# Odd layer of a two-block network: seven projections beside each convolution, and a new order of the weights, the spill and the spectra

## The diff under test

Before, the projections stood in three places (before the first inverse, before the second, after it). Now there is a list for each convolution: one after the transposes ("first"), three beside the product m = 0 ("during"), two beside the product m = 1 ("between") and one after the second inverse ("last"); `o_v` 4 to 7 and several `o_z` move to other convolutions. VectorE's product is a generator of three pieces (with `Tc` first, then `T`), and it drains one projection after each piece; the `q` parts are split in the order 0, 2, 1, 3. `o_v` 4 to 7 go to tiles of `x`, `o_z` 4 to 7 to `hy_v`; the multiplication with `z` is a step of its own (`times_z`). The four drains of the inverse stand before the four multiplications with `xs`. TensorE's ring of banks has 4 instead of 3. The DMA queue puts the weights past `o_v0` and the first spectrum ahead of the spill, no longer lets VectorE wait for the spill before the first `o_v`, and loads the weights past `o_z7` before it waits for the barrier "odd". The plan of the chunks follows the new lists.

```diff
+        first, during, between, last = Kernel.FILLS[k]
+        for name, t in first:
+            dense(name, (t,))
+        transforms("hyc", "dft_f", P, half, order, 0)
+        transforms("hyc", "dft_f", P, half, order, 1)
+        for name, t in during:
+            dense(name, (t,))
+        transforms("hyi", "dft_i", 2 * P, half, order, 0)
+        for name, t in between:
+            dense(name, (t,))
+        transforms("hyi", "dft_i", 2 * P, half, order, 1)
+        for name, t in last:
+            dense(name, (t,))
     dense("o_out")
     return plan
...
+    FILLS = (((("o_x1", 0),), (("o_x1", 1), ("o_x1", 2), ("o_x1", 3)), (("o_x2", 0), ("o_x2", 1)), (("o_x2", 2),)),
+             ((("o_x2", 3),), (("o_v", 4), ("o_v", 5), ("o_v", 6)), (("o_v", 7), ("o_z", 0)), (("o_z", 1),)),
+             ((("o_z", 2),), (("o_x1", 4), ("o_x1", 5), ("o_x1", 6)), (("o_x1", 7), ("o_z", 3)), (("o_x2", 4),)),
+             ((("o_x2", 5),), (("o_x2", 6), ("o_x2", 7), ("o_z", 4)), (("o_z", 5), ("o_z", 6)), (("o_z", 7),)))
+    def odd_v(self, t):
+        return self.hy_v[:, t, :] if t < 4 else self.x[:, t, :]
+    def odd_z(self, t):
+        return self.x[:, t, :] if t < 4 else self.hy_v[:, t - 4, :]
+    def odd_tile(self, name, t):
+        return {"o_v": self.odd_v, "o_z": self.odd_z, "o_x1": lambda t: self.hy_x1[:, t % 4, :],
...
         on, landed = self.ev.on, self.ev.landed
+        self.loads_past(sp, "o_v0")
+        def spectrum(half, order, m):
+            sp.wait_ge(*on(f"spec_stored{m}", 4 * order + 2 * half + 1))
+            sp.dma(self.hy_g[:, :, :], self.dram["spectra"][order, half, m]).then_inc(*landed("hy_g_in", half, order, m))
+        self.behind_barrier(sp, "odd_in")
+        spectrum(0, 0, 0)
         sp.dma(self.dram["x_spill"], self.x[:, :, :]).then_inc(*landed("x_spilled", "odd"))
+        for k, (half, order) in enumerate(self.work):
+            _, during, between, _ = self.FILLS[k]
+            self.loads_past(sp, "%s%d" % during[0])
+            sp.wait_ge(*on("hy_sg", half, order, 0))
+            sp.wait_ge(*on("hy_gs", half, order, 0))
+            spectrum(half, order, 1)
+            self.loads_past(sp, "%s%d" % between[0])
+            if k < 3:
+                sp.wait_ge(*on("hy_sg", half, order, 1))
+                sp.wait_ge(*on("hy_gs", half, order, 1))
+                spectrum(*self.work[k + 1], 0)
+        self.loads_past(sp, "o_z7")
...
-        self.ring, self.ring_at = (1, 2, 3), 0
+        self.ring, self.ring_at = (0, 1, 2, 3), 0
...
                 last.then_inc(*done("psum_full", use))
+            for f in first:
+                fill(*f)
             for m in range(2):
                 for cs in range(2):
                     self.transform_pe(pe, f"hyc_{half}_{order}_{m}", cs, self.u_parts, lambda k: ("dve_drain", ("hy_u", half, order, k)))
+            for f in during:
+                fill(*f)
+            inverse(half, order, 0)
+            for f in between:
+                fill(*f)
+            inverse(half, order, 1)
+            for f in last_:
+                fill(*f)
...
-        v.wait_ge(*on("x_spilled", "odd"))
...
+        def pointwise(half, order, m):
+            key, U = (half, order, m), self.hy_U[m]
+            re, s_, gr, gs = U[:, 0:2, :], U[:, 2:4, :], spec[:, 0:2, :], spec[:, 2:4, :]
+            v.wait_ge(*on("hy_g_in", *key))
+            v.wait_ge(*on("dve_drain", (f"hyc_{half}_{order}_{m}", 1, 0)))
+            if m or before:
+                v.wait_ge(*on("hy_q_lo", *((half, order, 0) if m else (*before, 1)), 3))
+            for i in range(2):
+                last = v.tt(Tc[i], U[:, 2 + i, :], spec[:, 2 + i, :], ALU.mult)
+            last.then_inc(*done("hy_tc", *key))
+            v.tt(T[:, :, :], re, gr, ALU.mult).then_inc(*done("hy_t", *key))
+            v.wait_ge(*on("hy_t", *key))
+            v.tt(re, re, gs, ALU.mult).then_inc(*done("hy_gs", *key))
+            for i in range(2):
+                last = v.tt(T[:, i, :], T[:, i, :], Tc[i], ALU.subtract)
+            last.then_inc(*done("hy_t", *key, "real"))
+            yield
+            v.wait_ge(*on("hy_t", *key, "real"))
+            v.tt(Tc[0], T[:, 0, :], T[:, 1, :], ALU.add).then_inc(*done("hy_q", *key, 0))
+            v.tt(Tc[1], T[:, 0, :], T[:, 1, :], ALU.subtract).then_inc(*done("hy_q", *key, 2))
+            v.wait_ge(*on("hy_sg", *key))
+            v.tt(re, re, s_, ALU.add)
+            v.settle()
+            v.tt(U[:, 2, :], U[:, 0, :], U[:, 1, :], ALU.subtract).then_inc(*done("hy_q", *key, 1))
+            v.tt(U[:, 3, :], U[:, 0, :], U[:, 1, :], ALU.add).then_inc(*done("hy_q", *key, 3))
+            yield
+            for i, src in ((0, Tc[0]), (2, Tc[1]), (1, U[:, 2, :]), (3, U[:, 3, :])):
+                v.wait_ge(*on("hy_q_hi", *key, i))
+                v.tt(q_lo[:, i, :], src, q_hi[:, i, :].bitcast(F32), ALU.subtract).then_inc(*done("hy_q_lo", *key, i))
+            yield
+        def times_z(t):
+            v.wait_ge(*on("act_drain", f"o_z{t}"))
+            v.wait_ge(*on("hy_new", t // 4, 1, t % 4))
+            v.tt(self.x[:, t, :], self.odd_z(t), self.odd_v(t), ALU.mult).then_inc(*done("hy_out", t))
...
+            fill(*first[0])
...
+            work = pointwise(half, order, 0)
+            for f in during:
+                next(work)
+                fill(*f)
+            self.lo_upto(v, f"hyi_{half}_{order}_0")
+            work = pointwise(half, order, 1)
+            next(work)
+            for f in between:
+                next(work)
+                fill(*f)
+            self.lo_upto(v, f"hyi_{half}_{order}_1")
+            if k == 2:
+                for t in range(4):
+                    times_z(t)
             before = (half, order)
+            fills, xs = ("o_x2", self.hy_x2) if order else ("o_x1", self.hy_x1)
             ev = lambda ap: ap.rearrange("p (a two) -> p two a", two=2)
             for c in range(4):
+                t = 4 * half + c
+                v_ = self.odd_v(t)
                 v.wait_ge(*on("psum_full", (f"hyi_{half}_{order}_1",)))
+                v.wait_ge(*(on("hy_new", half, 0, c) if order else on("dve_drain", f"o_v{t}")))
+                v.stt(ev(v_), ev(v_), self.col("skip", order * 8 + t), self.banks[4 + c].rearrange("p (two a) -> p two a", two=2),
+                      ALU.mult, ALU.add).then_inc(*done("dve_drain", ("hy_acc", half, order, c)))
+            for c in range(4):
+                t = 4 * half + c
+                v_ = self.odd_v(t)
+                v.wait_ge(*on("dve_drain", ("hy_acc", half, order, c)))
+                v.wait_ge(*on("dve_drain", f"{fills}{t}"))
+                v.tt(v_, v_, xs[:, c, :], ALU.mult).then_inc(*done("hy_new", half, order, c))
+            fill(*last_[0])
         for t in range(KT):
+            if t >= 4:
+                times_z(t)
+            self.split_dve(v, "o_out", t, self.x[:, t, :])
...
+            if name == "o_z":
+                a.wait_ge(*(on("x_spilled", "odd") if t < 4 else on("hy_out", t - 4)))
+                a.act(o, self.bank(use), ACT.Silu).then_inc(*done("act_drain", use))
+                return
+            if name == "o_v" and t >= 4:
+                a.wait_ge(*on("x_spilled", "odd"))
+            elif t >= 4:
+                a.wait_ge(*on("hy_new", 0, int(name[-1]) - 1, t % 4))
...
+            fill(*during[0])
+            q_high(half, order, 0)
+            fill(*during[1])
+            fill(*during[2])
+            self.hi_upto(a, f"hyi_{half}_{order}_0")
+            q_high(half, order, 1)
+            for f in between:
+                fill(*f)
+            self.hi_upto(a, f"hyi_{half}_{order}_1")
+            fill(*last_[0])
             before = (half, order)
-        a.wait_ge(*on("psum_full", "o_z7"))
         for t in range(KT):
-            a.wait_ge(*on("hy_new", t // 4, 1, t % 4))
```

More of the change, by code:

```diff
@@ L413, in dense @@
     def dense(name, tiles=None, tag=""):
-        for m in tiles or range(d[name].shape[0]):
+        for m in range(d[name].shape[0]) if tiles is None else tiles:
             plan.append((f"{name}{tag}{m}", d[name][m], d[name].shape[2], P, False))
@@ L445, in plan_chunks @@
     dense("e_out")
[L446 to L457, removed]
+    dense("o_v", range(4))
+    for k, (half, order) in enumerate(itertools.product(range(2), range(2))):
+        first, during, between, last = Kernel.FILLS[k]
[11 more added lines that the diff above has]
+            dense(name, (t,))
     dense("o_out")
@@ L2772, in butterfly_dve @@
         v.last.then_inc(*done("dve_drain", use))
-    FILLS = ((("o_x1", (0, 1, 2, 3)), ("o_x2", (0, 1)), ("o_x2", (2, 3))), (("o_z", (0, 1)), ("o_z", (2,)), ("o_z", (3,))))
+    FILLS = (((("o_x1", 0),), (("o_x1", 1), ("o_x1", 2), ("o_x1", 3)), (("o_x2", 0), ("o_x2", 1)), (("o_x2", 2),)),
[8 more added lines that the diff above has]
+        return {"o_v": self.odd_v, "o_z": self.odd_z, "o_x1": lambda t: self.hy_x1[:, t % 4, :],
+                "o_x2": lambda t: self.hy_x2[:, t % 4, :]}[name](t)
```

(152 more changed lines are left out.)

## The computation

```python
def long_conv(u, h_fwd, h_bwd, skip):
    ...  # by FFT: u * h_fwd + reversed(reversed(u) * h_bwd) + u * skip

def hyena_layer(s, cvec, norm_g, mod_w, mod_b, w_in, conv_w, ..., skip, w_out):
    h, gate = adaln_in(s, cvec, norm_g, mod_w, mod_b)
    p = h @ w_in                                  # 4 x 1024 columns: v, x1, x2, z
    u = dwconv(p[..., :3 * HY_W], conv_w)         # 3 taps along the positions
    v, x1, x2 = jnp.split(u, 3, axis=-1)
    filt = hyena_filters(...)
    z = x1 * long_conv(v, filt[:, 0, 0], filt[:, 0, 1], skip[0])
    y = x2 * long_conv(z, filt[:, 1, 0], filt[:, 1, 1], skip[1])
    return s + gate * ((y * jax.nn.silu(p[..., 3 * HY_W:])) @ w_out)
```

## Where the time went without the edit

| what | value |
|---|---|
| median of the timed runs | 3623.01 us |
| profiled execution, its own time | 3624.95 us |
| span of the profiled execution | 3623.2 us |
| TensorE busy in the span | 3240.8 us (89%) |
| VectorE / ScalarE / GpSimd busy | 53% / 33% / 7% |
| TensorE's waits from 3140 us to the end, for hy_v from its first writer / hy_U in all | 4.0 / 8.8 us |
| VectorE, split of one weight chunk (`w_lo`), mean in the layer | 1254 ns |
| VectorE, one of the two conv pieces that drain a projection, mean | 750 ns |

### One profiled run, no edit

The page is one execution under the profiler, slowest core; times in us unless marked ns, Lnnn a source line. Parts: engine busy times, 40 slices in busy tenths (PEclk is TensorE's granted clock), DMA queues, the critical chain, the costliest instruction groups (busy, mean ns, idle before and its releaser), DMA issues.

```text
span 3623.2 us, 37172 instructions
## 1 busy us (share of the span) xinstructions
PE 3240.8 (89%) x15078; PEld 2533.6 (70%) x15078; DVE 1925.9 (53%) x2644; ACT 1194.5 (33%) x1779; POOL 245.7 (7%) x203
## 2 busy tenths in 40 slices
PE   7999998999999899997799999699889899777776
PEld 5787866788776688873468887676578886566665
DVE  5545566554553443436567564425554443466664
ACT  4323343332331222233332223435533233222222
POOL 1000100000010000000000001000011210000000
PEclk9999999999999999997899999899989899788988
DMA  3333322243332232320035452321100002222222
GB/s 117 119 106 114 103 82 76 77 127 103 121 117 64 72 103 82 105 91 1 12 116 178 164 182 75 123 70 56 48 11 1 1 1 83 83 91 76 87 76 87
DMA packets 87025, 307.87 MB, mean 85 GB/s; under 512 B 8743, under 2 KB 22567, under 8 KB 84552
## 3 DMA queue, kind: packets, MB, share of 16 engines
q1 hardware_dynamic: 86856, 305.50, 26.0%
HBM read 290.79 MB, written 14.68 MB: 84 GB/s over the span
## 4 chain that ended last, share of the span: by engine, by line
PE 53%; DVE 11%; ACT 4%; issue 2%; DMA 1%; POOL 0%; DVEq 0%; POOLq 0%; SPq 0%; ACTq 0%
PE bank L322 51%; PE bank L325 2%; DVE x_tiles L331 1%; DVE hy_U L331 1%; DVE hy_T L331 1%; DVE w_lo L331 1%; ACT h_hi L328 1%; DVE tmp L339 1%; DVE hy_q_lo L331 1%; DVE rms L345 0%; ACT tmp L328 0%; DMA hy_g<-spectra 0%; ACT L328 0%; ACT w_hi L328 0%; DVE rstd L345 0%
## 5 line engine op out<-in xcount | busy, mean ns | idle before, releaser
L322 PE MATMUL bank<-h_lo,w_hi 128*128 128x512 f32 x2504 | 1036.0, 414 | 115.4 <-DVE w_lo L331 71.0
L322 PE MATMUL bank<-h_hi,w_hi 128*128 128x512 f32 x2504 | 1011.9, 404 | 0.0
L322 PE MATMUL bank<-h_hi,w_lo 128*128 128x512 f32 x2504 | 1010.6, 404 | 0.0
L322 PEld LDWEIGHTS bank<-h_lo,w_hi 128*128 128x128 f32 x2504 | 482.4, 193 | 303.6 <-issue 111.2
L331 DVE TENSOR_TENSOR w_lo<-w_raw,w_hi 128x1024 fp32r<-128x1024 f32 (+1 forms) x426 | 549.9, 1301 | 265.0 <-ACT w_hi L328 257.4
L322 PEld LDWEIGHTS bank<-h_hi,w_lo 128*128 128x128 f32 x2504 | 483.1, 193 | 119.3
L322 PEld LDWEIGHTS bank<-h_hi,w_hi 128*128 128x128 f32 x2504 | 484.0, 193 | 113.3 <-issue 4.1
L328 ACT ACTIVATE w_hi<-w_raw 128x1024 fp32r<-128x1024 f32 (+1 forms) x426 | 459.0, 1093 | 223.0 <-PE bank L322 143.5
L331 DVE TENSOR_TENSOR tmp<-bank,rstd 128x512 f32<-128x512 f32 x96 | 66.2, 690 | 316.9 <-PE bank L322 316.9
L328 ACT ACTIVATE x_tiles<-bank 128x512 f32<-128x512 f32 x208 | 124.0, 597 | 273.9 <-PE bank L322 145.1
L331 POOL TENSOR_TENSOR rms<-rms,square 128x512 f32<-128x512 f32 x63 | 81.3, 1290 | 1394.2 <-ACT square L328 1394.2
(11 more groups left out here) (369 smaller groups left out, 4379.8 us busy)
## 6 DMA issues: line engine op xcount, KB each, us to landing
w_raw<-in_ffn_gate SPq DMA_DIRECT2D x88, 512.0 KB, 4.4
w_raw<-in_ffn_up SPq DMA_DIRECT2D x88, 512.0 KB, 3.7
w_raw<-in_ffn_down SPq DMA_DIRECT2D x64, 704.0 KB, 4.2
w_raw<-in_dft_f SPq DMA_DIRECT2D x24, 512.0 KB, 3.7
w_raw<-in_e_mod SPq DMA_DIRECT2D x24, 512.0 KB, 3.6
w_raw<-in_o_mod SPq DMA_DIRECT2D x24, 512.0 KB, 3.7
w_raw<-in_e_na SPq DMA_DIRECT2D x20, 512.0 KB, 3.6
w_raw<-in_e_dn SPq DMA_DIRECT2D x20, 512.0 KB, 3.6
```

The source lines that it names most:

```text
L322: return self.issue(lambda e: e.matmul(out, lhs, rhs, start=start, stop=stop, **kw))
```

## A guess before measuring

TensorE was taken to set the end, waiting for VectorE. Saved waits 33, clock 12 and start 10, less 2 at the end, made 53 us: likeliest 3570 us, range 3542 to 3594.

## Measured

Run time went down by 1.5%.

The changed kernel takes 3567.21 us (median; 3565.33 to 3569.03), the kernel before on the same chip 3623.52 us: ratio 0.9845, 95% interval 0.9828 to 0.9862. It is faster by 56 us; 3570 was forecast. The spans of the profiled executions differ by the same (3623.2 and 3567.2 us).

A forecast was written before the change was run, and what follows sets the result against it.

The forecast's parts named there:

- one term: In the convolutions: waits for the product, hy_v, hy_U and splits fall from about 89 us to 56, 33 saved.
- New waits behind the pieces: In each convolution: TensorE newly waits for w_lo, about 5, 3 and 5 us, as splits come behind pieces.
- Waits of 89 us: In the convolutions: waits for the product, hy_v, hy_U and splits become some 4 x 14 = 56 us.
- Fewer stalls: TensorE's granted clock, 0.84 around the first two products: fewer stalls give back about 12 us.
- The start: At the start: VectorE no longer waits for the spill, 7.2 us, with about 3 of slow clock behind it.
- The end: At the end: restore still precedes the second split, last four tiles pass VectorE, ScalarE, VectorE singly; 2 us lost.
- The way to the other side: In convolutions: splits also wait for ScalarE, 30 us each instead of 14; kernel ends at 3646 us; slower given 0.04.

## Afterwards

### Why the prediction was right, and where it was off

**The main cause.** TensorE set the end and waited for VectorE; in the convolutions its waits fell from 89.2 to 46.4 us, and the stretch from 365.9 to 316.3. That mechanism was forecast. No single part of the change did it all. Put back one at a time in the changed kernel (3567.2 us), the old order of VectorE beside the products (all drains, then the product in one go) costs 19.6 us, the old ring of three banks 13.7, the spill at the head of the queue 9.3. That is 42.6 of 56.3 us; by the lengths in the traces, which leave out what scatters before the changed part, it is 20.2, 15.3 and 6.4, 41.9 of 54.7. The sums suppose that the parts add up.

The 13 us that remain were not taken away by a run. The traces offer one thing of that size: the waits for hy_v, 17.1 us before and 3.8 after (hy_v and hy_x). Projections stood behind each second inverse before, too, but VectorE drained the inverse only behind the last of them:

```profile
3268.71 1.53 DVE L339 SCALAR_TENSOR_TENSOR hy_x<-bank,cols_sb,hy_x 128x511 f32<-128x511 f32 x2 [2.93 <-ACT hy_x L328]
3270.16 0.74 DVE L339 SCALAR_TENSOR_TENSOR hy_v<-hy_v,cols_sb,bank 128x512 f32<-128x512 f32 x1
```

```profile
3271.78 0.36 PE L325 MATMUL bank<-consts,hy_v 128*128 128x128 f32 x1 [3.82 <-DVE hy_v L331]
```

In the changed kernel it drains the inverse first, while TensorE computes the last projection:

```profile
3239.55 2.72 DVE L339 SCALAR_TENSOR_TENSOR hy_v<-hy_v,cols_sb,bank 128x512 f32<-128x512 f32 x4 [2.22 <-PE bank L322]
```

Another 2.0 of the 17.1 us went because `o_v` 4 to 7 no longer stand right ahead of the transposes. The waits for hy_v fell as much (to 3.8 us) in the kernel with the old order beside the products, which keeps this one. That they are the 13 us is argued, not shown by an experiment.

**The division needs more of the change.** This the prediction did not say: it put three projections beside the product and the pieces into one term. In the changed kernel the division, with drains between the pieces, is worth 19.6 us; in the kernel before, one divided product or both moved the time by nothing measurable (3621.55 us against 3622.49, and 3620.14 against 3623.63). There the waits for the product and for split weights together went only from 63.0 to 54.2 and 55.4 us, and TensorE's busy time rose by 6 and 8 us. The traces name two reasons. VectorE begins its second product behind four drains: 35 us after its part of the forward transforms with the first product divided (3193.7 to 3228.8), against 25 us behind three drains in the changed kernel (3187.1 to 3212.4). And the spectrum of the second product stands in the queue behind a load of weights, which the change moved too: VectorE waited 6.9 and 7.9 us for spectra in these two kernels, and never in the changed one. Which of the two counts for more, and whether the fourth bank has a part in it, no run shows.

**New waits behind the pieces, forecast as about 5, 3 and 5 us in each convolution.** Right in kind, and in size for two of three: 4.6 us behind the first piece, 5.3 to 5.9 in the second product, but 0 to 0.9 us for the middle one. The mechanism is shown: with the whole product ahead of the split the wait was 10.8 us instead of 4.6.

**Waits of 89 us were to become 56, 33 saved.** They became 46.4, so 42.8 were saved. The middle wait and the waits left for hy_v were put too high.

**Fewer stalls were to give back 12 us of clock.** The stretch shrank by 49.6 us, 42.8 of them waits, which leaves 6.8 for the clock and all else. Some 3 of these 6.8 are what the twelve short waits for hy_U cost beyond the 8.8 us that the trace counts (an estimate: one of 0.74 us, measured with three banks, costs 1.0). The mean granted clock rose from 0.89 to 0.92 only: each of the eight waits of 4.6 us or more is still followed by matmuls at the lower of the two levels (1.2 GHz; they start every 0.43 us instead of 0.23). The prediction named no row for the 12, and it was at least 5 too high.

**The start, forecast as 7.2 us of waiting and 3 of slow clock.** TensorE's wait there fell from 7.12 to 0.80 us, by 6.3; the other 1.3 of the 7.6 us at the first transpose lay before the changed part already. With the spill back at the head of the queue 6.4 us were lost again. The 72 matmuls behind the gap took 19.57 us instead of 19.77: TensorE, which waited for each tile of h before them, was at the lower level of the clock in either kernel when they began (starts every 0.43 us). The 3 us were a mistake.

**The end, forecast as 2 lost.** 1.2 us lost, and by the forecast's reasons. From the last inverse to the issue of the restore of x it takes 17.5 us instead of 13.4, as the last four tiles go through VectorE, ScalarE and VectorE one by one; from there to the first matmul behind the second split 9.1 instead of 11.8, as the weights are there and only the restore (7.62 us) is awaited, no longer the load behind it (8.89).

So the sum, 33 + 12 + 10 - 2 = 53, came out as 42.8 + 6.8 + 6.3 - 1.2 = 54.7, and 1.3 us of scatter: the saved waits were put 10 too low, the clock and the start 9 too high together. That 3570 came within 3 us of 3567 is in part luck; that the time would fall by some 50 us is not.

**The way to the other side** was that ScalarE serves the product's high halves ahead of the next split, and the waits in a convolution become 30 us. The hold exists, but it is small: VectorE waits 1.65 us for w_hi before its middle split, where TensorE is not held up by more than 0.9 us, and 1.64 us before the split of the second product, which is a part of TensorE's 5.3 to 5.9 us there.

### What to carry to other kernels

When one engine's work is cut into pieces so that another can be fed between them, ask where the next block of that work begins in program order: if it stays behind the same drains, or its data behind the same loads in the queue, most of the wait only moves, as here from 63.0 us for the product and split weights to 54.2, with no time gained. Look at both before you cut. The wait grows with what stands in front of the split (6.2 us more work, 6.2 us more wait), so the split of the next operand ahead of a piece is what to try next; no run here did. Short waits for a bank can be worth a fourth bank: twelve of about 0.74 us cost 12 to 15 us. And drain first what the next stage reads: a drain that stood behind two others left TensorE waiting 3.8 us.

### What the runs showed of the hardware

VectorE's multiplication of 128x1024 values (`hy_U<-hy_U,hy_g`) takes 3.28 us where GpSimd multiplies beside it, and the like one just before 1.22 us. GpSimd's instruction ran from 3188.45 to 3191.65 us (times on GpSimd are rough); VectorE's, begun at 3189.45, ended at 3192.73, which is 1.08 us after GpSimd's end and nearly the time that it needs alone (1.22). These times fit an instruction that was held, not slowed. The Trainium skill says so in "SBUF — State Buffer", section "SBUF: two separate sides": a VectorE instruction with two inputs in SBUF and a GpSimd instruction that reads SBUF share a pair of ports, whoever comes first has it for the whole instruction, and the other blocks; the trace agrees. The change moved that hold from one instruction to another (before, `hy_T<-hy_T,rms` took 2.71 us instead of 0.68, and ended 0.55 us after GpSimd's), and saved none of it: 2.0 us before, 2.1 after.
